# Moving a third of layer 1's conditioning from layer 0's feed-forward part into layer 1's mixer, with visits inside the job sequences

**Profile.** The page is one execution under the profiler, slowest core; times in us unless marked ns, Lnnn a source line. Parts: engine busy times, 40 slices in busy tenths (PEclk is TensorE's granted clock), DMA queues, the critical chain, the costliest instruction groups (busy, mean ns, idle before and its releaser), DMA issues.

```text
span 3502.3 us, 58323 instructions
## 1 busy us (share of the span) xinstructions
PE 3335.8 (95%) x23904; PEld 3077.9 (88%) x23904; DVE 1947.6 (56%) x3768; ACT 1424.8 (41%) x2454; POOL 144.8 (4%) x189
## 2 busy tenths in 40 slices
PE   6989999898999999999998999999899999999998
PEld 2778877788999999999988998889799999999997
DVE  2445543557565455544556556556776646655664
ACT  1334334335443334333435453353454434443443
POOL 2000010002000000000001000101100000000001
PEclk7999999999999999999999999999999999999999
DMA  8766676864777777777763444435344444444443
GB/s 303 249 202 202 204 228 198 271 216 154 231 227 234 235 231 236 231 236 233 232 216 121 128 136 121 119 103 175 114 140 150 151 150 151 150 149 149 150 144 112
DMA packets 484122, 646.41 MB, mean 185 GB/s; under 512 B 25742, under 2 KB 427514, under 8 KB 483528
## 3 DMA queue, kind: packets, MB, share of 16 engines
q1 hardware_dynamic: 473472, 608.51, 55.1%
q0 software_dynamic: 10384, 34.17, 3.5%
HBM read 628.10 MB, written 14.49 MB: 183 GB/s over the span
## 4 chain that ended last, share of the span: by engine, by line
PE 87%; DMA 4%; DVE 3%; issue 2%; ACT 2%; DVEq 1%; ACTq 0%; POOL 0%; SPq 0%; POOLq 0%
PE PS L1422 86%; DMA RAW<-in_w_ada 3%; PE PS L1439 1%; PE PS L1426 1%; DVE WLO L963 1%; DMA RAW<-in_w_out 1%; ACT WHI L656 0%; DVEq L954 0%; DVE CY L1165 0%; DVEq L977 0%; DMA RAW<-in_w_in 0%; ACTq L644 0%; DMA KEEP<-in_k_keep 0%; POOL SQ L542 0%; DVE ST L1142 0%
## 5 line engine op out<-in xcount | busy, mean ns | idle before, releaser
L963 DVE TENSOR_TENSOR WLO<-RAW,WHI 128x512 fp32r<-128x512 f32 x1584 | 1057.8, 690 | 1074.4 <-ACT WHI L656 1055.4
L656 ACT ACTIVATE WHI<-RAW 128x512 fp32r<-128x512 f32 x1584 | 976.7, 629 | 1441.0 <-PE PS L1422 1109.3
L1422 PE MATMUL PS<-HH,WHI 128*128 128x320 f32 (+1 forms) x4384 | 1392.0, 318 | 55.2 <-DVE WLO L963 24.6
L1422 PE MATMUL PS<-HL,WHI 128*128 128x320 f32 (+1 forms) x4384 | 1367.8, 312 | 0.0
L1422 PE MATMUL PS<-HH,WLO 128*128 128x320 f32 (+1 forms) x4384 | 1367.4, 312 | 0.0
L1422 PEld LDWEIGHTS PS<-HH,WHI 128*128 128x128 f32 (+1 forms) x4384 | 828.5, 189 | 121.1 <-issue 80.3
L1422 PEld LDWEIGHTS PS<-HL,WHI 128*128 128x128 f32 (+1 forms) x4384 | 828.6, 189 | 0.0
L1422 PEld LDWEIGHTS PS<-HH,WLO 128*128 128x128 f32 (+1 forms) x4384 | 828.1, 189 | 0.0
L1422 PE MATMUL PS<-MH,WHI 128*128 128x320 f32 x1920 | 605.6, 315 | 18.5 <-DVEq L977 9.5
L1422 PE MATMUL PS<-MH,WLO 128*128 128x320 f32 x1920 | 596.8, 311 | 0.0
L1422 PE MATMUL PS<-ML,WHI 128*128 128x320 f32 x1920 | 596.8, 311 | 0.0
(11 more groups left out here) (277 smaller groups left out, 1723.2 us busy)
## 6 DMA issues: line engine op xcount, KB each, us to landing
RAW<-in_w_ada SPq DMA_DIRECT2D x384, 512.0 KB, 4.7
RAW<-in_ffn_w_up SPq DMA_DIRECT2D x352, 512.0 KB, 3.6
RAW<-in_ffn_w_down SPq DMA_DIRECT2D x176, 512.0 KB, 3.6
RAW<-in_w_in SPq DMA_DIRECT2D x160, 512.0 KB, 3.8
RAW<-in_w_out SPq DMA_DIRECT2D x64, 512.0 KB, 3.9
RAW<-in_w_in SPq DMA_DIRECT2D x32, 384.0 KB, 3.8
ST<-in_state_gla POOLq DMA_DIRECT2D x8, 576.0 KB, 5.6
out_gla_s<-ST POOLq DMA_DIRECT2D x8, 576.0 KB, 4.2
```

What stands on the lines that cost most here:

```text
L656: A(WHI[:, g % 4], RAW[:, u % 4, c % 4:c % 4 + 2, :], ACT.Copy).then_inc(hi_ready, 1)
L963: V.tensor_tensor(WLO[:, g % 4], RAW[:, u % 4, c % 4:c % 4 + 2, :], WHI[:, g % 4].bitcast(f32), ALU.subtract).then_inc(split_ready, 1)
L1422: return nc.tensor.matmul(out, w, x, start=start, stop=stop)
```

**Starting point.**

| | before |
|---|---|
| time, median of 3 runs (range) | 3503.85 us (3501.37 to 3511.33) |
| profiled execution: time, span | 3504.13 us, 3502.3 us |
| busy: TensorE, its weight load, VectorE, ScalarE | 95%, 88%, 56%, 41% |
| chain that ended last: TensorE line 1422; loads of w_ada | 86%; 3% |
| 230 to 900 us (layer 0's mixer): TensorE waited for low halves (WLO); for w_ada loads | 6.6 us in 5 waits; 9.1 us in 8 |
| the same stretch: waited for VectorE's ST of line 1142; for ScalarE's signals of line 647 | 3.6 us in 4; 1.8 us in 3 |
| last conditioning product starts | 1836.8 us |

**Computes.**

```python
c_act = jax.nn.silu(c)
for l in range(DEPTH):
    mod = c_act @ w_ada[l] + b_ada[l]                  # (9, 2048) @ (2048, 12288)
    sh1, sc1, g1, sh2, sc2, g2 = jnp.split(mod, 6, axis=-1)
    hn = _rmsnorm(x, norm1_g[l]) * (1 + sc1) + sh1
    m = _token_mixers(hn, ..., w_in[l], ..., w_out[l]) # GLA, RG-LRU and retention heads
    x = x + g1 * m
    hn = _rmsnorm(x, norm2_g[l]) * (1 + sc2) + sh2
    x = x + g2 * _conv_ffn(hn, ..., ffn_w_up[l], ..., ffn_w_down[l])
y = _rmsnorm(x, final_g)
```

**Patch.** Supers 6 to 9 of layer 1's conditioning (shift and scale of its second norm), 64 of 192 units, move from layer 0's feed-forward part into layer 1's mixer. The eight that stay are spread thinner (two units at one of four places in place of one of two). In both mixers `visits` lists the places, two units each; at some of them (`hole`) the visit does not stand at the granule's boundary but behind the transposes of the `kt` and `rkt` jobs, or between the two pairs of `kvs` jobs.

```diff
--- before.py
+++ after.py
@@ -38,6 +38,9 @@
 ADA_COLS = 1024
 SUPERS = 6 * D // ADA_COLS
 FIRST = (0, 2)
+KT, KVS, RKT_AT = range(39, 72, 10), range(41, 72, 10), range(109, 119, 3)
+BEHIND_KT, AMID_KVS, BEHIND_RKT = 0.25, 0.5, 0.25
+LATE = (6, 7, 8, 9)
 
 C_N1, C_N2, C_BADA = 0, 16, 32
 C_GN, C_CW, C_CB, C_BA, C_BX, C_LAM, C_RN, C_FG, C_AL = 128, 134, 158, 164, 170, 176, 182, 186, 202
@@ -117,6 +120,24 @@
     return mix, ffn
 
 
+def hole(w):
+
+    if w in KT:
+        return BEHIND_KT
+    if w in KVS:
+        return AMID_KVS
+    return BEHIND_RKT if w in RKT_AT else 0
+
+
+def visits(l):
+
+    heads = [33 + 10 * h + k for h in range(H) for k in (0, 2, 4, 6, 8)]
+    if l == 0:
+        return [15, 17, 19, 21, 23, 25, 27, 28] + heads + [73, 74, 76, 77, 79, 80, 82, 83, 85, 86, 88, 89, 91, 92, 94, 95, 97, 98, 100, 101,
+                         103, 104, 106, 107, 109, 111, 112, 113, 115, 116, 117, 118, 119, 121, 122, 123]
+    return heads + [73, 75, 77, 84, 92, 96, 98, 100, 109, 112, 115, 121]
+
+
 def stream():
 
 
@@ -132,11 +153,17 @@
             supers = []
             if (l, half) == (0, 0):
                 supers = [((0, 1), -1, (8, 2, 2, 2, 2)), ((0, 3), 5, (3, 3, 3, 3, 2, 2))]
-                supers += [((0, 4), 14, (0, 2) * 7 + (2,)), ((0, 5), 30, (0, 2) * 7 + (2,))]
-                supers += [((0, 6 + j), 46 + 13 * j, (0, 2, 2) * 4) for j in range(6)]
             elif half == 1 and l + 1 < DEPTH:
-                supers = [((l + 1, s), 21 * s, (0, 2, 0, 2, 0, 2, 0, 2, 0, 0) * 2) for s in range(SUPERS)]
+                early = [s for s in range(SUPERS) if s not in LATE]
+                supers = [((l + 1, s), 32 * j, (0, 2, 0, 0) * 8) for j, s in enumerate(early)]
             beside = {}
+            if half == 0:
+                some_s = LATE if l else range(4, SUPERS)
+                for j, w in enumerate(visits(l)):
+                    s, k = some_s[j // 8], j % 8 * 2
+                    beside.setdefault(w, []).extend(("A", l, KC * s + k + i) for i in range(2))
+                    if k == KC - 2:
+                        beside.setdefault(w + 1, []).append(("M", l, s))
             for (of, s), first, per in supers:
                 k = 0
                 for t, m in enumerate(per):
@@ -171,7 +198,7 @@
                     if kind == "A":
                         count += 1
                         later.append((w, ("A", of, x, count), len(marks)))
-                    marks.append((len(grans), kind, of, x, count))
+                    marks.append((len(grans) + (hole(w) if kind == "A" and half == 0 else 0), kind, of, x, count))
             for _, a, mark in later:
                 marks[mark] += (len(units),)
                 units.append(a)
@@ -1584,6 +1611,7 @@
                     reach(f"kt{h}", l)
                     b = bank(f"kt{h}", l)
                     turn(f"kt{h}", l, [(b[0:n, DK * t:DK * t + DK], KP[:, 1, tok]) for t, (tok, n) in enumerate(tiles)])
+                    ada(passed[0] + BEHIND_KT)
                     reach(f"kv{h}_0", l)
                     if h == 0:
                         pe.wait_ge(v_ready, l * 2 + 1)
@@ -1618,6 +1646,8 @@
                                 op = mm(b[half][0:DK, DV * j:DV * j + DV], KTMM[r, 2 * i + j, :], VTM[r, 2, v0:v0 + DV], True, True)
                                 if j:
                                     op.then_inc(job_done, 1)
+                        if i == 0:
+                            ada(passed[0] + AMID_KVS)
 
             def lru(l):
                 reach("hs", l)
@@ -1680,6 +1710,7 @@
                     reach(f"rkt{h}", l)
                     b = bank(f"rkt{h}", l)
                     turn(f"rkt{h}", l, [(b[0:n, DR * t:DR * t + DR], k[:, tok]) for t, (tok, n) in enumerate(tiles)])
+                    ada(passed[0] + BEHIND_RKT)
                     reach(f"roe{h}", l)
                     pe.wait_ge(att_ready, l * 8 + h + 5)
                     by_sequence(f"roe{h}", l, RQE[:, s, :], RST[:, h], DR)
```

**Effect.** The edit saved 0.87% of the run time.

The changed kernel takes 3476.19 us (median of 4, 3472.74 to 3482.08) against 3505.0 us of the kernel before beside it (3501.37 to 3511.33): a ratio of 0.9913, 95% interval 0.9901 to 0.9926. It is faster, by 0.9%. The profiled execution (3482.08 us, span 3480.2 us) is the slowest of its four, so its trace shows 22 us of the difference and not 29.

The account below looks back on a forecast made before the run. TensorE was taken to bound the kernel wherever the change touches. Layer 0's feed-forward part -38, layer 1's mixer +25 and layer 0's mixer -5 sum to -18 us, near 3485 us, 8 times in 10 within 3466 to 3503.

Parts of the forecast that it names:

- The units that leave the feed-forward part bring 38 us, all on the path: Layer 0's feed-forward part: 64 of 192 conditioning units leave a stage where TensorE is always busy, saving 38 us.
- The price taken from counts in a window, 0.59 us a unit: Layer 0's feed-forward part: 2184 other records make 320 of 400 us, leaving 40 us for 68 units.
- Layer 1's mixer takes back 25 us: Layer 1's mixer: 38 us of arriving work, less 7 and 11 us of waits, plus 5 us, grows it about 25 us.
- Places inside the sequences were to save 7 us: Layer 1's mixer: visits inside job sequences take most of 7.7 us of waits (3.7, 2.2 and 1.8 us).
- 11 us of waits for low halves were to go and 5 us for loads to come: Layer 1's mixer, weight boundaries: some 11 of 17.9 us low-half waits won, 5 us lost to conditioning loads.
- Layer 0's mixer gains 5 us: Layer 0's mixer: keeps 128 units, a few now inside sequences with waits of 3.6 and 1.8 us; about 5 us back.
- The way to a slower kernel, load buffers filled with conditioning: Layer 1's mixer: conditioning fills four load buffers, nothing absorbed, some 15 us new waits, near 3517 us; slower had chance 0.11.

Follow-up runs that it names:

- the second measurement: The whole changed kernel run once more, nothing else altered, against the kernel before on the same chip: 3478.2 us, ratio 0.9922 (0.9909 to 0.9934).

**Why the prediction was right, and which of its terms was not.**

The main cause of the measured 27 to 30 us (ratios of 0.9922 and 0.9913): two units of conditioning that are placed inside a job sequence run while TensorE would have waited for another engine. With every visit put back to a granule's boundary the kernel kept only 9.5 us (ratio 0.9973) of the 27.3 us that it has with them (0.9922). The smaller rest is the move itself: 64 units leave a stage in which TensorE is always busy, which gets 42.3 us shorter, and with every visit at a boundary the stage that takes them gets 37.8 us longer. That is 4.5 us of the 9.5 (interval 6 to 13 us); where the others come from stays open.

The prediction was 3485 us, within 3466 to 3503; 3476 and 3478 us were measured. Its sum was -38 + 25 - 5 = -18 us.

- *The units that leave the feed-forward part bring 38 us, all on the path.* Right; it is 42.3 us. With the 64 units computed nowhere that stage is as long as with the change, 1029.8 us against 1072.1 us. The price taken from counts in a window, 0.59 us a unit, is that of the products: two units between weight tiles cost 1.20 us by the starts, and 32 such visits 38.4 us. The term left out what goes with them: four small products (on ROWS) for each finished super, 0.45 us, which is 1.8 us for the four supers, and a wait for VectorE late in the stage that fell from 2.1 to 1.0 us. About 1 us stays open.
- *Layer 1's mixer takes back 25 us.* It takes 28.3 us (659.6 us against 631.3 us; with the units computed nowhere 631.9 us). Places inside the sequences were to save 7 us and save 9.5 us: with the visits at boundaries the mixer is 669.1 us long. The step that failed is the rest of it: at the boundaries 11 us of waits for low halves were to go and 5 us for loads to come, so that 38 us of products would have made the mixer 32 us longer, and with every visit at a boundary it grew by 37.8 us. In the changed kernel the waits for low halves fell by 7.9 us (17.9 to 10.0) and loads cost only 1.0 us, but the modulation (2.7), the copy of the rows (1.1) and VectorE's queue (2.6 more) came on top: 7.4 us of new waits against the 7.9. So the boundaries gave little back. (VectorE's queue is the least certain of these: in the profile of the second measurement it took 1.1 us more, not 2.6.)
- *Layer 0's mixer gains 5 us.* The sign is right and the size is half: with nothing changed but layer 0's own visits the kernel came 10.5 us below before, and with the same visits at boundaries it gained nothing (ratio 0.9999). The 5 us counted two rows of waits, for ST and for ScalarE's signals. The timeline of layer 1 gives what a place saves against the boundary: 0.80 us behind `kt` (1.15 less 0.35), 0.99 us between the `kvs` pairs (1.00 less 0.01), and 0.61 to 0.70 us behind `rkt`. The four, four and three places of layer 1 make 9.2 us of its 9.5; four of each, as layer 0 has them, make an estimated 9.8 us of its 10.5.
- *The way to a slower kernel, load buffers filled with conditioning.* It did not come. TensorE waited once for a load of w_ada in layer 1's mixer, for 1.0 us, though the stage's transfers rose from 126 to 172 GB/s.

For the move the forecast was -38 + 25 = -13 us and the stages say -42.3 + 28.3 = -14.0 us. That this came out so close is luck: the first term was 4.3 us too small and the second 3.3 us, and the two cancel. Of what the total missed, 5.5 us lie in layer 0's mixer.

The three stages add to -42.3 + 28.3 - 10.5 = -24.5 us. By their ratios the two measurements of the whole say 30.5 us (0.9901 to 0.9926, which is 26 to 35 us) and 27.3 us (0.9909 to 0.9934, 23 to 32 us). The sum lies inside the second interval and just outside the first, and no run settles it. In the profile of the second measurement the stages make -13.1 - 42.6 + 29.1 - 1.1 = -27.7 us, so most of the difference lies in layer 0's mixer (-13.1 for -10.5).

The Trainium skill's Perfetto Trace Analysis (section Optimization Strategy) advises to look for the gaps on the engine that limits, with the semaphore behind each, and to interleave regimes whose busiest engine differs. The trace agrees on the first: the gaps inside the sequences made the larger part here, some 18 us. The second no run here shows, as TensorE is the busiest engine in both stages.

**What to carry to other kernels.**

Independent work that can run at any time is best put where the bounding engine waits on a reply from another engine, in the middle of a short dependent sequence, and not at the nearest convenient boundary: here the same two units cost 1.00 to 1.20 us at most boundaries and 0.01 to 0.35 us a few instructions later, behind `kt` and between the `kvs` pairs. Moving work from a saturated stage to one with idle time brought little by itself here, 4.5 us of 42, though the stage that took it had 43 us of idle time; look for the gap in which the work will stand, by the starts of the instructions around it, before counting the stage's idle time as a credit. Run the place and the move apart, since their gains mix in one total.

**What the runs showed that was not expected.**

- A stage of the same code keeps its length from kernel to kernel: layer 0's feed-forward part was 1029.5 to 1029.8 us in five profiles with 128 units and 1072.0 to 1072.4 us in three with 192, and layer 1's was 950.0 to 951.4 us in all eight. Layer 0's mixer does not: with the schedule of the change it ended between 805.5 and 815.1 us in four profiles, with a granted clock of 0.97 to 0.99 between 170 and 480 us. A difference of 5 us in that stage needs timed rounds, not one profile.
- The idle time of layer 1's mixer fell only from 43.1 to 35.7 us, though 36 us of products came in. Of what is left, 11 us lie at the stage's two ends (65 and 6.5 us long), around the norms, where no visit stands, with one wait of 7.9 us, and 18 us between the first visit and the last (1981 to 2454 us).
